# Gated networks of a two-block transformer: PSUM banks per network, weights ahead, the mean square's place, and who makes the low parts

## The chip, the core and the metric

The kernel runs on one core of one Trainium2 chip. The metric is the device time of one execution in microseconds (us); lower is better. Each core has TensorE (PE in the profile, its weight loads PEld), VectorE (DVE), ScalarE (ACT), GpSimd (POOL) and SyncE (SP, which here issues every DMA). TensorE writes its products to PSUM, 8 banks of 128 x 512 fp32; VectorE and ScalarE read them there.

## The reference

One sequence of 512 tokens of width 1024, in fp32, goes through two blocks. The first has a convolution and attention mixer, a cross attention to a memory of 256 rows and a gated FFN with a short convolution. The second has two layers, each a gated network, a mixer, and another gated network, and it is the second that the change touches:

```python
for i in range(2):
    h = rmsnorm_2(x, ffn1_norm[i])
    x = x + 0.5 * (silu(h @ w_gate1[i]) * (h @ w_up1[i])) @ w_down1[i]      # f10, f11
    h = rmsnorm_2(x, mix_norm[i])
    x = x + (pool_mixer(h) if i == 0 else mla_mixer(h))                     # pool, mla
    h = rmsnorm_2(x, ffn2_norm[i])
    x = x + 0.5 * (silu(h @ w_gate2[i]) * (h @ w_up2[i])) @ w_down2[i]      # f20, f21
```

rmsnorm_2 divides by the root of the mean square over the 1024 channels and multiplies by a gain. The hidden width is 2816, that is 22 tiles of 128.

## The kernel before

**Layout.** x lies transposed in SBUF, as 8 tiles of 128 channels x 512 tokens. Every operand of a product is split in two fp32r parts, a high part (a rounded copy made by ScalarE: wh, hxh, bh, th) and a low part (the rest, made by a subtraction: wl, hxl, bl, tl), and a product is three matmuls: high by high, low by high, high by low (`mm3`, lines 579 to 581; 1853 to 1855 in the block products). The normalisation is split as well: products work on x times the gain, and the division by the root is applied to the result, by multiplying with `rs`, a tile that holds the inverse root of every token.

**A gated network** (`block_tensor`, `block_scalar`, `block_vector`, `block_gpsimd`, one function for each engine, all in the same order of steps) runs over 22 hidden tiles in three rounds of 8, 8 and 6 (`ROUNDS_OF`). In a round it makes the gate and up product of each tile; then come 8 down products of 128 output channels over the round's tiles, each of which is scaled (`y`, line 2117) and added to x (line 2120). The first three tiles of the network are the opening: plain products over all 8 input tiles. The very first is a `linear_pair`: gate and up of tile 0 together, so that split k of the input is used by both, in the order of k. Most later tiles use seven products of half the depth and half the width in place of eight (`block_product`, steps UP_LEFT to S4, with sums of weights from `sum_step` and sums of inputs from `turned_sums_vector`); tiles 5, 10, 13 and 18 are plain. The last two steps of a round's last tile stand between the first pieces of the down products. One step of this list is `s` in the loops, and `which1`, `which2` are the steps one and two before it.

**Weights.** SyncE fetches units of weights into four raw slots (three outside these networks), in one written-out order; ScalarE makes wh (line 517) and VectorE wl (line 526) of each unit, in that order too. `weights_ahead(step, e, i, halves)` makes all units that lie within so many half slots behind unit i; a down unit takes two halves, and wh and wl have 8 halves in these networks, 6 elsewhere. A unit can be made only when the unit that held its slot is done on TensorE.

**The mean square.** While the last down products of the network before run, ScalarE squares the new x tiles (line 640) and GpSimd adds the squares (line 645). In the opening TensorE sums over channels (`square_sums`, line 654 or 662), VectorE takes the mean (`mean_square`, line 670), GpSimd its inverse root (`inverse_root`, line 677), TensorE spreads it over the partitions (`spread_rows`, line 687) and ScalarE keeps it as `rs` (`keep_rows`, line 694). `spread_rows` stands behind the up product of tile 1, in f10 behind the gate product of tile 2 (f10 is in the list `LATE`); TensorE goes on in its order only when the root is there. `gate_plain_vector` (line 2017) then multiplies the gate products by `rs`, which frees their banks.

**Banks.** A `Ring` deals out banks in turn; `take` gives the next bank and the name of the use that must have been freed. Banks 5 and 6 serve the small sums and rows. `wide` is a ring of the other six (0 to 4, and 7), with which the pool stage works; the mla stage begins with the ring of banks 0 to 4. The gated networks have rings of their own, the same for all four: a_banks (0, 1) for the gate, c_banks (2, 3) for up and sums, b_banks (4, 7) for one of the block products and for tile 2 of the opening, down_banks (4, 7, 0, 2).

**Low parts of the gated tiles.** `join_blocks` or `join_plain_vector` makes a gated tile on VectorE, ScalarE makes its high part bh (`h_high_scalar`, line 1971), and GpSimd its low part bl (`h_low`, line 2029); the down products read both.

Each engine works in its own written order and waits for semaphores; an instruction that waits holds up all behind it on its engine.

Of the kernel before, what the change touches and what calls it, by code (L numbers as in the profile page):

```python
# [267 lines left out]
def build(nc, wts, xT, memT, pos, cols, ident_d, perm_d, rope_d, pool_d, mask_d, out):  # L268
    with ExitStack() as ctx:
# [1526 lines left out]
        a_banks, c_banks, b_banks = Ring(banks[0:2]), Ring(banks[2:4]), Ring([banks[4], banks[7]])  # L1796
        down_banks = Ring([banks[i] for i in (4, 7, 0, 2)])
# [26 lines left out]
        def block_product(e, nm, c, which):  # L1824
            i = part_no[(nm, c), which]
            h, lo = weights_of(i)
            if which == UP_LEFT:
                b, old = a_banks.take((nm, "a", c))
                e.wait_ge(*sig.at(old))
            elif which == S2:  # L1830
                b = a_banks.of((nm, "a", c))
                e.wait_ge(*sig.at(("kept", nm, c, UP_LEFT)))
            elif which == S3:
                b = a_banks.of((nm, "a", c))
                e.wait_ge(*sig.at(("kept", nm, c, S2)))
            elif which == GATE_RIGHT:
                b = a_banks.of((nm, "a", c))
                e.wait_ge(*sig.at(("kept", nm, c, S3)))
            elif which == UP_RIGHT:
                b, old = b_banks.take((nm, "b", c))  # L1840
                e.wait_ge(*sig.at(old))
            elif which == S1:
                b, old = c_banks.take((nm, "c", c))
                e.wait_ge(*sig.at(old))
            else:
                b = c_banks.of((nm, "c", c))
                e.wait_ge(*sig.at(("gate right", nm, c)))
# [10 lines left out]
        def half_product(e, nm, c, which):  # L1858
            i = part_no[(nm, c), which]
            top = which in (GATE_TOP, UP_TOP)  # L1860
            ring, name = (a_banks, (nm, "a", c)) if which in (GATE_TOP, GATE_LOW) else (c_banks, (nm, "c", c))
# [5 lines left out]
        def opening_product(e, nm, c, which):  # L1867
# [3 lines left out]
            if which == GATE:  # L1871
                g, old_g = gate_ring(c).take((nm, "a", c))
                e.wait_ge(*sig.at(old_g))
            if which == UP or c == 0:
                p, old_p = up_ring(c).take((nm, "c", c))
# [20 lines left out]
        def down_step(e, nm, rnd, m, ks):  # L1896
            c0, n = ROUNDS_OF[rnd]
            i = down_unit(nm, rnd, m)
            b, (h, lo) = down_banks.of((nm, "bank", rnd, m)), weights_of(i)
# [7 lines left out]
        def block_tensor(e, nm):  # L1907
            for rnd, (c0, n) in enumerate(ROUNDS_OF):
# [7 lines left out]
                for m in range(2):  # L1916
                    _, old = down_banks.take((nm, "bank", rnd, m))
# [7 lines left out]
                for m in range(2, KC):  # L1925
                    _, old = down_banks.take((nm, "bank", rnd, m))
# [30 lines left out]
        def keep_scalar(e, nm, c, which):  # L1957
# [3 lines left out]
            e.activation(t[:, :], a_banks.of((nm, "a", c))[:, LEFT], ACT.Copy).then_inc(*sig.up("sum_kept", ("kept", nm, c, which)))  # L1961
# [11 lines left out]
        def up_left_vector(e, nm, c):  # L1973
# [4 lines left out]
            e.tensor_tensor(t[:, LEFT], b_banks.of((nm, "b", c))[:, LEFT], kept_turn.of((nm, "kept", c, UP_LEFT))[:, :], ALU.add) \  # L1978
                .then_inc(*sig.up("block_made", ("up left", nm, c), ("free", (nm, "b", c)), ("free", (nm, "kept", c, UP_LEFT))))

        def gate_right_vector(e, nm, c):
# [4 lines left out]
            e.tensor_tensor(t[:, RIGHT], c_banks.of((nm, "c", c))[:, LEFT], kept_turn.of((nm, "kept", c, S3))[:, :], ALU.add) \  # L1986
                .then_inc(*sig.up("block_made", ("gate right", nm, c), ("free", (nm, "kept", c, S3))))

        def gate_scaled_vector(e, nm, c):
# [5 lines left out]
            e.tensor_tensor(t[:, LEFT], a_banks.of((nm, "a", c))[:, LEFT], rs[:, LEFT], ALU.mult) \  # L1995
                .then_inc(*sig.up("block_made", ("gate", nm, c), ("free", (nm, "a", c))))

        def up_right_vector(e, nm, c):
# [3 lines left out]
            e.tensor_tensor(t[:, RIGHT], c_banks.of((nm, "c", c))[:, LEFT], kept_turn.of((nm, "kept", c, S2))[:, :], ALU.add) \  # L2002
# [9 lines left out]
        def gate_plain_vector(e, nm, c):  # L2012
# [4 lines left out]
            e.tensor_tensor(t[:, :], gate_ring(c).of((nm, "a", c))[:, :], rs[:, :], ALU.mult) \  # L2017
                .then_inc(*sig.up("block_made", ("gate", nm, c), ("free", (nm, "a", c))))

        def join_plain_vector(e, nm, c):  # L2020
# [3 lines left out]
            e.tensor_tensor(g[:, :], up_ring(c).of((nm, "c", c))[:, :], g[:, :], ALU.mult) \  # L2024
# [13 lines left out]
        def block_scalar(e, nm, ended, next_nm, next_gain):  # L2038
            weights_ahead(high, e, U_OF[nm] - 1)
            for rnd in range(3):  # L2040
# [25 lines left out]
                for m in range(KC):  # L2066
                    weights_ahead(high, e, down_unit(nm, rnd, m), 4)
# [3 lines left out]
        def block_vector(e, nm, next_nm, next_gain):  # L2071
            weights_ahead(low, e, U_OF[nm] - 1)
            for rnd in range(3):
                order = tile_order(rnd)
                for s in range(len(order) + 1):
                    (c, which), (c1, which1) = (step_of(order, s - n) for n in range(2))
                    if which1 == S3:
                        gate_right_vector(e, nm, c1)
                    if which:
# [6 lines left out]
                    if rnd == 0 and s == (3 if nm in LATE else 2):  # L2086
# [1165 lines left out]
```

## Time and profile before

| | us |
|---|---|
| median of 3 runs | 2576.35 (2576.18 to 2578.07) |
| the profiled execution | 2575.47 |
| its span, first to last instruction | 2574.1 |
| TensorE busy | 2485.6 (97%) |
| VectorE busy | 1743.2 (68%) |
| ScalarE busy | 1126.4 (44%) |
| GpSimd busy | 529.4 (21%) |

The busy times are sums over one profiled execution; the span lies 1.37 us inside that execution's time. In the rows below a timeline row gives the start in us from the span's start, the duration, engine, line and operation, out<-in by the program's names with partitions x elements, and in brackets the engine's idle time just before it and what ended that. Bank tiles are named main (banks 0 to 2), score (3, 4), turn (5, 6) and out (7).

### The profile page before, as it was taken

The numbers are of one execution on the slowest core, as the hardware profiler recorded it, in microseconds if no ns is written. First come the engines' busy times: TensorE is split into PE (matmuls) and PEld (weight loads), VectorE is DVE, ScalarE is ACT, GpSimd is POOL, SyncE is SP. The second block draws the span as 40 slices with busy tenths as digits, with TensorE's granted clock in tenths as the row PEclk, the third lists the DMA queues.
The fourth block names the chain that finished last, engine by engine and source line by source line (L and its number), as shares of the span: only waits on it lengthen the run. The fifth ranks groups of instructions, "written<-read, shape, count | busy, mean of one in ns | idle before, by whom it ended". The sixth has DMA issues, their size and how long they took to land.

```text
span 2574.1 us, 34915 instructions
## 1 busy us (share of the span) xinstructions
PE 2485.6 (97%) x13802; PEld 2142.7 (83%) x13802; DVE 1743.2 (68%) x2659; ACT 1126.4 (44%) x1915; POOL 529.4 (21%) x389
## 2 busy tenths in 40 slices
PE   8999999999999999998999998999999999899999
PEld 7767777888887989887889896989887888698988
DVE  5896656665537867676858676777776666677776
ACT  4485443444323534344435344434343554453433
POOL 3672404222203101022101011101011431110100
PEclk9999999999999999998999999999999999999999
DMA  4212312332232323222233332323222111232323
GB/s 170 74 42 66 99 41 82 99 97 92 96 94 80 107 91 107 91 78 68 92 95 110 96 93 88 107 91 107 90 90 83 46 50 59 73 107 91 107 90 99
DMA packets 66514, 227.66 MB, mean 88 GB/s; under 512 B 7216, under 2 KB 8752, under 8 KB 66352
## 3 DMA queue, kind: packets, MB, share of 16 engines
q1 hardware_dynamic: 66352, 225.44, 27.6%
q8 instruction: 110, 1.80, 0.3%
q14 instruction: 52, 0.43, 0.1%
HBM read 223.31 MB, written 2.10 MB: 88 GB/s over the span
## 4 chain that ended last, share of the span: by engine, by line
PE 82%; DVE 11%; ACT 3%; issue 3%; POOL 1%; DMA 1%; SPq 0%; DVEq 0%; ACTq 0%; POOLq 0%
PE main L579 12%; PE main L580 11%; PE main L581 11%; PE main L1855 6%; PE main L1854 6%; PE main L1853 6%; PE score L579 5%; PE score L580 4%; PE score L581 4%; DVE wl L526 2%; PE out L579 2%; PE out L580 2%; PE out L581 2%; PE score L1853 2%; PE score L1855 2%
## 5 line engine op out<-in xcount | busy, mean ns | idle before, releaser
L526 DVE TENSOR_TENSOR wl<-raw,wh 128x512 fp32r<-128x512 f32 (+2 forms) x523 | 551.5, 1059 | 287.0 <-ACT wh L517 285.5
L517 ACT ACTIVATE wh<-raw 128x512 fp32r<-128x512 f32 (+2 forms) x523 | 425.4, 829 | 468.7 <-PE main L581 272.1
L2029 POOL TENSOR_TENSOR bl<-tmp,bh 128x512 fp32r<-128x512 f32 x88 | 135.9, 1545 | 1067.9 <-ACT bh L1971 1067.9
L579 PE MATMUL main<-hxh,wh 128*128 128x512 f32 x808 | 323.1, 400 | 33.2 <-DVE tmp L2117 7.7
L580 PE MATMUL main<-hxl,wh 128*128 128x512 f32 x808 | 318.3, 394 | 0.0
L581 PE MATMUL main<-hxh,wl 128*128 128x512 f32 x808 | 317.6, 393 | 0.0
L1855 PE MATMUL main<-th,wl 128*128 128x256 f32 x840 | 237.7, 283 | 0.0
L1854 PE MATMUL main<-tl,wh 128*128 128x256 f32 x840 | 237.7, 283 | 0.0
L1853 PE MATMUL main<-th,wh 128*128 128x256 f32 x840 | 237.6, 283 | 0.0
L579 PEld LDWEIGHTS main<-hxh,wh 128*128 128x128 f32 x808 | 153.9, 190 | 73.6 <-DVE x L3035 8.5
L645 POOL TENSOR_TENSOR acc<-acc,sq 128x512 f32<-128x512 f32 (+1 forms) x88 | 126.1, 1433 | 398.2 <-ACT sq L640 392.9
L517 ACT ACTIVATE wh<-sum 128x512 fp32r<-128x512 f32 x240 | 145.0, 622 | 118.4 <-DVE sum L552 90.4
L526 DVE TENSOR_TENSOR wl<-sum,wh 128x512 fp32r<-128x512 f32 x240 | 171.4, 727 | 25.3 <-ACT wh L517 22.2
L581 PEld LDWEIGHTS main<-hxh,wl 128*128 128x128 f32 x808 | 153.8, 190 | 33.1
L580 PEld LDWEIGHTS main<-hxl,wh 128*128 128x128 f32 x808 | 154.1, 191 | 29.2
L1853 PEld LDWEIGHTS main<-th,wh 128*128 128x128 f32 x840 | 161.2, 192 | 1.1
L1854 PEld LDWEIGHTS main<-tl,wh 128*128 128x128 f32 x840 | 161.2, 192 | 1.1
L1855 PEld LDWEIGHTS main<-th,wl 128*128 128x128 f32 x840 | 161.2, 192 | 0.0
L579 PE MATMUL main<-bh,wh 128*128 128x512 f32 x352 | 137.7, 391 | 3.0 <-DVE wl L526 3.0
L581 PE MATMUL main<-bh,wl 128*128 128x512 f32 x352 | 137.0, 389 | 0.0
L580 PE MATMUL main<-bl,wh 128*128 128x512 f32 x352 | 137.0, 389 | 0.0
L579 PE MATMUL score<-hxh,wh 128*128 128x512 f32 x304 | 120.6, 397 | 1.4 <-DVE wl L526 1.3
(507 smaller groups left out, 6103.9 us busy)
## 6 DMA issues: line engine op xcount, KB each, us to landing
raw<-in_wts SPq DMA_DIRECT2D x375, 512.0 KB, 3.5
raw<-in_wts SPq DMA_DIRECT2D x52, 384.0 KB, 3.1
x<-in_xT SPq DMA_DIRECT2D x4, 512.0 KB, 7.3
out<-x SPq DMA_DIRECT2D x8, 256.0 KB, 2.0
memx<-in_memT SPq DMA_DIRECT2D x1, 1024.0 KB, 9.7
raw<-in_wts SPq DMA_DIRECT2D x4, 256.0 KB, 2.6
band<-in_pool SPq DMA_DIRECT2D x1, 768.0 KB, 5.1
rope<-in_rope SPq DMA_DIRECT2D x1, 512.0 KB, 7.2
```

What stands on the lines that cost most here:

```text
L517: e.activation(halves_of(wh, i), src, ACT.Copy).then_inc(*sig.up("weight_high", ("high", i)))
L526: e.tensor_tensor(halves_of(wl, i), src, f(halves_of(wh, i)), ALU.subtract) \
L579: e.matmul(o, ah, bh, start=start, stop=False)
L580: e.matmul(o, ah, bl, start=False, stop=False)
L581: return e.matmul(o, al, bh, start=False, stop=stop)
L645: e.tensor_tensor(acc[:, 0:n], acc[:, 0:n], sq_turn(nm).of(("sq", nm, k))[:, 0:n], ALU.add) \
L1853: e.matmul(b[:, LEFT], h[:, k, :], mh, start=first and k == 0, stop=False, skip_group_check=not first)
L1854: e.matmul(b[:, LEFT], h[:, k, :], ml, start=False, stop=False, skip_group_check=not first)
L1855: made = e.matmul(b[:, LEFT], lo[:, k, :], mh, start=False, stop=k == 3, skip_group_check=not first)
L2029: e.tensor_tensor(bl[:, c % 8, :], tile_turn.of((nm, "gate", c))[:, :], f(bh[:, c % 8, :]), ALU.subtract) \
```

## The change

Six things are altered.

- Each network calls `lay_banks` when TensorE comes to it. It takes the six banks of `wide` from the place where that ring stands, w0 to w5: w0 and w2 for the gate, w1 and w3 for up and sums, w4 and w5 for the third ring, and w4, w5, w0, w1 for the down products. Then it moves `wide` on by two. For f11 and f21 the place is set first, to the slots 2 and 3. The fixed shifts of `wide` and `mainb` at the end of a network go.
- In the down loops weights are made 6 halves ahead, not 4, and the sums of weights 8 halves ahead, not 6.
- `mean_square` in the opening stands at the head of step 3 (step 4 in f10); before it stood inside step 2 (step 3 in f10), behind the weights and ahead of `turned_sums_vector` and `turned_low_vector` of that step.
- `gate_plain_vector` of tiles 0 and 1 stands ahead of the weights of step 5, not behind them.
- `h_low` goes from GpSimd to VectorE, three steps behind S4 or two behind UP_LOW, and in steps 8 to 10 for the opening's tiles.
- `split_low` of the next stage's input tile m - 1 stands behind the addition to x of tile m, where that of tile m stood.

```diff
-        a_banks, c_banks, b_banks = Ring(banks[0:2]), Ring(banks[2:4]), Ring([banks[4], banks[7]])
-        down_banks = Ring([banks[i] for i in (4, 7, 0, 2)])
+        rings, FIRST_BANK = {}, {"f11": 2, "f21": 3}
+
+        def lay_banks(nm):
+            if nm in FIRST_BANK:
+                wide.pass_over((FIRST_BANK[nm] - wide.n) % 6)
+            w = [wide.slots[(wide.n + j) % 6] for j in range(6)]
+            rings[nm] = Ring([w[0], w[2]]), Ring([w[1], w[3]]), Ring(w[4:6]), Ring(w[4:6] + w[0:2])
+            wide.pass_over(2)
+
+        def gate_banks(nm):
+            return rings[nm][0]
+
+        def sum_banks(nm):
+            return rings[nm][1]
+
+        def up_banks(nm):
+            return rings[nm][2]
+
+        def down_banks(nm):
+            return rings[nm][3]
+
         kept_turn, tile_turn = Ring(kept_slots), Ring(tmp_slots)
         LEFT, RIGHT = slice(0, Q), slice(Q, 2 * Q)
         TURNED = {S1: 0, S2: 1, GATE_RIGHT: 2, S3: 3}
 
-        def gate_ring(c):
-            return b_banks if c == OPENING - 1 else a_banks
-
-        def up_ring(c):
-            return b_banks if c == OPENING - 1 else c_banks
+        def gate_ring(nm, c):
+            return up_banks(nm) if c == OPENING - 1 else gate_banks(nm)
+
+        def up_ring(nm, c):
+            return up_banks(nm) if c == OPENING - 1 else sum_banks(nm)
...
-                b, old = a_banks.take((nm, "a", c))
+                b, old = gate_banks(nm).take((nm, "a", c))
...
         def block_tensor(e, nm):
+            lay_banks(nm)
             for rnd, (c0, n) in enumerate(ROUNDS_OF):
...
-            wide.pass_over(2 * FT + (3 if nm == "f11" else 0))
-            mainb.pass_over(KC + (1 if nm == "f21" else 0))
...
-                    weights_ahead(high, e, down_unit(nm, rnd, m), 4)
+                    weights_ahead(high, e, down_unit(nm, rnd, m))
                     if rnd == 2 and next_nm:
                         split_high(e, next_nm, m, next_gain, ("x", nm, m))
...
-                for s in range(len(order) + 1):
-                    (c, which), (c1, which1) = (step_of(order, s - n) for n in range(2))
+                for s in range(len(order) + 4):
+                    (c, which), (c1, which1), (c2, which2), (c3, which3) = (step_of(order, s - n) for n in range(4))
                     if which1 == S3:
                         gate_right_vector(e, nm, c1)
+                    if rnd == 0 and s == (4 if nm in LATE else 3):
+                        mean_square(e, nm, 1.0 / D)
+                    if rnd == 0 and s == 5:
+                        gate_plain_vector(e, nm, 0)
+                        gate_plain_vector(e, nm, 1)
                     if which:
                         weights_ahead(sum_weights, e, part_of(nm, c, which), AHEAD + 3)
                         weights_ahead(low, e, part_of(nm, c, which))
...
                         turned_sums_vector(e, nm, 0)
                         turned_sums_vector(e, nm, 1)
                         turned_low_vector(e, nm, 0)
-                    if rnd == 0 and s == (3 if nm in LATE else 2):
-                        mean_square(e, nm, 1.0 / D)
                     if rnd == 0 and 2 <= s < 5:
                         if s < 4:
                             turned_sums_vector(e, nm, s)
                         turned_low_vector(e, nm, s - 1)
-                    if rnd == 0 and s == 5:
-                        gate_plain_vector(e, nm, 0)
-                        gate_plain_vector(e, nm, 1)
                     if rnd == 0 and s == 6:
                         gate_plain_vector(e, nm, 2)
                     if rnd == 0 and 6 <= s < 9:
...
                         gate_plain_vector(e, nm, c)
                     elif which == UP_LOW:
                         join_plain_vector(e, nm, c)
+                    if rnd == 0 and 8 <= s < 11:
+                        h_low(e, nm, s - 8)
                     if which1 == S4:
                         join_blocks(e, nm, c1)
+                    if which3 == S4:
+                        h_low(e, nm, c3)
+                    if which2 == UP_LOW:
+                        h_low(e, nm, c2)
                 for m in range(KC):
-                    weights_ahead(sum_weights, e, down_unit(nm, rnd, m), AHEAD)
-                    weights_ahead(low, e, down_unit(nm, rnd, m), 4)
+                    weights_ahead(sum_weights, e, down_unit(nm, rnd, m), AHEAD + 2)
+                    weights_ahead(low, e, down_unit(nm, rnd, m))
                     y, old = tile_turn.take((nm, "y", rnd, m))
                     e.wait_ge(*sig.at(old))
                     e.wait_ge(*sig.at(("unit", down_unit(nm, rnd, m))))
-                    e.scalar_tensor_tensor(y[:, :], down_banks.of((nm, "bank", rnd, m))[:, :], 0.5, rs[:, :], ALU.mult, ALU.mult) \
+                    e.scalar_tensor_tensor(y[:, :], down_banks(nm).of((nm, "bank", rnd, m))[:, :], 0.5, rs[:, :], ALU.mult, ALU.mult) \
                         .then_inc(*sig.up("y_scaled", ("y", nm, rnd, m), ("free", (nm, "bank", rnd, m)), *([("free", ("rs", nm))] if (rnd, m) == (2, KC - 1) else [])))
                     e.wait_ge(*sig.at(("y", nm, rnd, m)))
                     e.tensor_tensor(x[:, m, :], x[:, m, :], y[:, :], ALU.add) \
                         .then_inc(*sig.up("x_even", ("x", nm, m) if rnd == 2 else ("x", nm, rnd, m), ("free", (nm, "y", rnd, m))))
-                    if rnd == 2 and next_nm:
-                        split_low(e, next_nm, m, next_gain)
+                    if rnd == 2 and next_nm and m:
+                        split_low(e, next_nm, m - 1, next_gain)
+            if next_nm:
+                split_low(e, next_nm, KC - 1, next_gain)
...
         def block_gpsimd(e, nm, next_nm):
             inverse_root(e, nm)
-            for c in range(FT):
-                h_low(e, nm, c)
```

The other places only name the new rings (`gate_banks(nm)` for a_banks, `sum_banks(nm)` for c_banks, `up_banks(nm)` for b_banks, `down_banks(nm)`).

## Rows read from the trace of the kernel before

**Rows 1.** Busy time by stretch, the four bodies of the networks, summed.

```profile
sum 1175.00, PE 1173.86 PEld 1072.96 DVE 847.27 ACT 503.76 POOL 136.07; mean PE 293.46 PEld 268.24 DVE 211.82 ACT 125.94 POOL 34.02
```

**Rows 2.** Timeline of TensorE at the seams: start, duration, [idle before, ended by].

```profile
1163.98 0.39 PE L579 MATMUL main<-wh,hxh 128*128 128x256 f32 x1 [0.72 <-DVE tmp L2117]
...
1170.61 0.34 PE L662 MATMUL turn<-ones,acc 128*128 128x1 f32 x1 [4.94 <-ACT sq L640]
...
1205.61 0.76 PE L579 MATMUL main<-hxh,wh 128*128 128x512 f32 x1 [5.33 <-DVE x L2209]
...
1574.69 0.76 PE L579 MATMUL main<-hxh,wh 128*128 128x512 f32 x1 [6.41 <-DVE tmp L2117]
...
1931.89 0.50 PE L579 MATMUL main<-hxh,wh 128*128 128x512 f32 x1 [1.29 <-DVE tmp L2117]
...
1936.37 0.79 PE L579 MATMUL main<-hxh,wh 128*128 128x512 f32 x1 [3.51 <-DVE wl L526]
...
2213.26 0.79 PE L579 MATMUL main<-hxh,wh 128*128 128x512 f32 x1 [7.35 <-DVE x L3035]
```

**Rows 3.** Stretches: us, busy and (count) of each engine, PEclk, DMA share, GB/s.

```profile
836.97:842.00 5.03, 5.03 (x24) 4.23 (x25) 5.00 (x7) 2.58 (x4) 0.00 (x0) 1.00 0.01 3
...
1170.61:1179.94 9.33, 9.33 (x44) 9.33 (x45) 3.34 (x9) 4.36 (x8) 1.02 (x1) 0.50 0.40 153
...
1234.68:1237.96 3.28, 3.28 (x10) 2.80 (x11) 3.28 (x6) 1.06 (x1) 0.00 (x0) 0.50 0.34 135
...
sum 28.06, PE 28.06 PEld 24.19 DVE 14.61 ACT 12.93 POOL 7.03; mean PE 5.61 PEld 4.84 DVE 2.92 ACT 2.59 POOL 1.41
```

**Rows 4.** Timeline of TensorE in last down products, first and last of twelve.

```profile
1144.39 0.47 PE L579 MATMUL score<-bh,wh 128*128 128x512 f32 x1 [0.51 <-DVE wl L526]
...
1926.27 0.47 PE L579 MATMUL main<-bh,wh 128*128 128x512 f32 x1 [0.50 <-DVE wl L526]
```

**Rows 5.** Timelines of ScalarE and VectorE: last square and splits.

```profile
1169.86 0.61 ACT L640 ACTIVATE sq<-x 128x512 f32<-128x512 f32 x1
...
1576.10 0.75 DVE L716 SCALAR_TENSOR_TENSOR hxl<-x,colsb,hxh 128x512 fp32r<-128x512 f32 x1 [0.79 <-ACT hxh L708]
...
2213.99 0.75 DVE L716 SCALAR_TENSOR_TENSOR hxl<-x,colsb,hxh 128x512 fp32r<-128x512 f32 x1 [0.79 <-ACT hxh L708]
```

**Rows 6.** Timeline of TensorE at spread_rows in the four openings.

```profile
836.97 0.29 PE L687 MATMUL turn<-ident,stat 128*128 128x128 f32 x1 [2.82 <-POOL stat L677]
...
1234.68 0.45 PE L687 MATMUL turn<-ident,stat 128*128 128x128 f32 x1 [3.75 <-POOL stat L677]
...
1599.64 0.27 PE L687 MATMUL turn<-ident,stat 128*128 128x128 f32 x1
...
2241.86 0.48 PE L687 MATMUL turn<-ident,stat 128*128 128x128 f32 x1 [3.56 <-POOL stat L677]
```

**Rows 7.** Timeline of VectorE in f20's opening.

```profile
1230.56 0.69 DVE L552 TENSOR_TENSOR sum<-raw 128x512 f32<-128x512 f32 x1 [3.91 <-DMA raw<-in_wts]
...
1233.10 0.15 DVE L670 TENSOR_SCALAR stat<-turn 128x4 f32<-128x4 f32 x1
...
1236.08 0.68 DVE L552 TENSOR_TENSOR sum<-raw,raw 128x512 f32<-128x512 f32 x1
```

**Rows 8.** Timeline of TensorE behind the openings of f10 and f11.

```profile
843.99 0.39 PE L1853 MATMUL main<-hxh,wh 128*128 128x256 f32 x1 [0.92 <-DVE tmp L2017]
...
846.39 0.39 PE L1853 MATMUL score<-hxh,wh 128*128 128x256 f32 x1 [0.70 <-DVE tmp L2017]
...
1613.76 0.39 PE L1853 MATMUL score<-hxh,wh 128*128 128x256 f32 x1 [0.72 <-DVE tmp L2017]
```

**Rows 9.** Groups: xcount | busy us, mean ns | idle; one VectorE row.

```profile
L2029 POOL TENSOR_TENSOR bl<-tmp,bh 128x512 fp32r<-128x512 f32 x88 | 135.9, 1545 | 1067.9 <-ACT bh L1971 1067.9
...
L2009 DVE TENSOR_TENSOR tmp<-tmp,tmp 128x512 f32<-128x512 f32 x60 | 41.3, 688 | 2.5
...
849.51 1.79 DVE L526 TENSOR_TENSOR wl<-sum,wh 128x512 fp32r<-128x512 f32 x1
```

More of the change, by code:

```diff
@@ L1860, in half_product @@
             top = which in (GATE_TOP, UP_TOP)
-            ring, name = (a_banks, (nm, "a", c)) if which in (GATE_TOP, GATE_LOW) else (c_banks, (nm, "c", c))
+            ring, name = (gate_banks(nm), (nm, "a", c)) if which in (GATE_TOP, GATE_LOW) else (sum_banks(nm), (nm, "c", c))
             if top:
@@ L1898, in down_step @@
             i = down_unit(nm, rnd, m)
-            b, (h, lo) = down_banks.of((nm, "bank", rnd, m)), weights_of(i)
+            b, (h, lo) = down_banks(nm).of((nm, "bank", rnd, m)), weights_of(i)
             e.wait_ge(*sig.at(("low", i)))
@@ L1916, in block_tensor @@
                 for m in range(2):
-                    _, old = down_banks.take((nm, "bank", rnd, m))
+                    _, old = down_banks(nm).take((nm, "bank", rnd, m))
                     e.wait_ge(*sig.at(old))
@@ L1925, in block_tensor @@
                 for m in range(2, KC):
-                    _, old = down_banks.take((nm, "bank", rnd, m))
+                    _, old = down_banks(nm).take((nm, "bank", rnd, m))
                     e.wait_ge(*sig.at(old))
                     down_step(e, nm, rnd, m, range(n))
-            wide.pass_over(2 * FT + (3 if nm == "f11" else 0))
-            mainb.pass_over(KC + (1 if nm == "f21" else 0))
         def left_copy_scalar(e, nm, k):
@@ L1960, in keep_scalar @@
             e.wait_ge(*sig.at(("unit", part_no[(nm, c), which])))
-            e.activation(t[:, :], a_banks.of((nm, "a", c))[:, LEFT], ACT.Copy).then_inc(*sig.up("sum_kept", ("kept", nm, c, which)))
+            e.activation(t[:, :], gate_banks(nm).of((nm, "a", c))[:, LEFT], ACT.Copy).then_inc(*sig.up("sum_kept", ("kept", nm, c, which)))
         def silu_scalar(e, nm, c):
@@ L1985, in gate_right_vector @@
             e.wait_ge(*sig.at(("unit", part_no[(nm, c), S1])))
-            e.tensor_tensor(t[:, RIGHT], c_banks.of((nm, "c", c))[:, LEFT], kept_turn.of((nm, "kept", c, S3))[:, :], ALU.add) \
+            e.tensor_tensor(t[:, RIGHT], sum_banks(nm).of((nm, "c", c))[:, LEFT], kept_turn.of((nm, "kept", c, S3))[:, :], ALU.add) \
                 .then_inc(*sig.up("block_made", ("gate right", nm, c), ("free", (nm, "kept", c, S3))))
@@ L1994, in gate_scaled_vector @@
             e.wait_ge(*sig.at(("unit", part_no[(nm, c), GATE_RIGHT])))
-            e.tensor_tensor(t[:, LEFT], a_banks.of((nm, "a", c))[:, LEFT], rs[:, LEFT], ALU.mult) \
+            e.tensor_tensor(t[:, LEFT], gate_banks(nm).of((nm, "a", c))[:, LEFT], rs[:, LEFT], ALU.mult) \
                 .then_inc(*sig.up("block_made", ("gate", nm, c), ("free", (nm, "a", c))))
@@ L2001, in up_right_vector @@
             e.wait_ge(*sig.at(("kept", nm, c, S2)))
[L2002 removed]
+            e.tensor_tensor(t[:, RIGHT], sum_banks(nm).of((nm, "c", c))[:, LEFT], kept_turn.of((nm, "kept", c, S2))[:, :], ALU.add) \
                 .then_inc(*sig.up("block_made", ("up", nm, c), ("free", (nm, "c", c)), ("free", (nm, "kept", c, S2))))
```

22 lines of the change are left out of this document (11 added, 11 removed).

## The prediction, made before the changed kernel was run

> **What bounds the kernel now.** I read the busy times by stretch first. In the four stretches that hold the bodies of the gated networks f10, f20, f11 and f21, TensorE is busy 1173.86 of 1175.00 us and VectorE 847.27 us, 72% [rows 1]. Nothing that this change does on VectorE, ScalarE or GpSimd can shorten those bodies, since the matmuls stay the same in number and size. What is left is TensorE's idle time at the seams: where one network ends and the next stage begins, in the last down product, and in each opening. So I next read TensorE's timeline at each seam, where the bracket gives the idle time and what ended it [rows 2], and after that the granted clock of the stretches behind long waits [rows 3].
>
> The reader is to see two things there. The seams cost 0.72 + 4.94 + 5.33 + 6.41 + 1.29 + 3.51 + 7.35 = 29.55 us of idle time. And behind five of them TensorE ran at a granted clock of 0.50, the lower of its two levels (1.2 and not 2.4 GHz), for 28.06 us, which is 14.0 us more than the same work takes at the upper level. The kernel's 2.82 us wait was followed by a clock of 1.00, its 3.75 us wait by 0.50 [rows 3, 6].
>
> **Banks.** In before.py the rings are fixed: down_banks ends on banks 0 and 2, and the next opening takes its first pair from a_banks and c_banks (0 to 3). So f11's first pair waits for the scaled y of the last down product (L2117), f20's for the last pooled x (L2209), f21's for the last x of the attention (L3035); the pool and mla stages also wait for L2117 [rows 2]. With lay_banks each network continues the six-bank ring. Working the ring through: f10 gets 4, 7, 0, 1, 2, 3, the pool stage then starts on bank 0; f20 gets 4, 7, 0, 1, 2, 3; f11 2, 3, 4, 7, 0, 1; f21 3, 4, 7, 0, 1, 2. Each down ring is the last two of these and then the first two, so its last two tiles (m = 6, 7) lie in w0 and w1, and the next stage opens on banks that were freed two tiles earlier. For f20 that is the banks of pooled tiles 2 and 3 instead of 7; for f21 banks 3 and 4 instead of one of the output product's; for mla banks 0 and 1, freed by m = 4, 5. Inside a network the order of reuse is as before.
>
> What is late next is the normalised input, split k of `normed`. A pair takes k in order, six matmuls each; 24 matmuls, four of them small, take 5.03 us at the upper clock [rows 3], so at least 0.21 us each, so split 7 is wanted no earlier than 7 x 1.26 = 8.8 us after the start. In before, counted from the end of TensorE's previous work (the wait's end less its length), the last split ended 8.6 us later at f11 (1576.85 - 1568.28) and 8.8 us at f21 (2214.74 - 2205.91) [rows 2, 5]. Both come in time even unchanged; f20 and mla have the same chain behind a last x. In f20 and f11 split_low now also runs one tile behind x, so VectorE no longer stands waiting for ScalarE before the next y. I take the waits of f20, f11, mla and f21 as gone, 23.9 us, and keep 0.1 for the weights of f21's second pair. From below the price is 0, from above two VectorE passes of 0.69 us [rows 9] for each pair whose last split comes late, 5.6 us in all.
>
> At the pool stage the wait for the sum of squares remains in part. Its last square ended 1170.47, 7.2 us after the last down product (1163.98 - 0.72) [rows 2, 5]. In the new order, three units ahead, the weights of the third pool unit stand before the last y and wait for that product's slot: wh, wl, then y, x, hxh and the square, one behind the other. Three ScalarE passes at the square's 0.61 us [rows 5] and three on VectorE at 0.69 [rows 9] are 3.9 us. TensorE has pool map to do from 1163.98 to 1165.67 (1170.61 - 4.94), 1.7 us, so 2.2 stay of 5.66: 3.4 gained.
>
> The clock: with those waits gone or under 2.82 us, I take the 14.0 us back whole. That is 4.7 at the pool stage (9.33 us at 0.50) and 9.3 at the other four [rows 3]. The bounds are 9.3, if the pool stage stays low, and 14.0.
>
> **Weights three units ahead.** In the last down product of f10, f20 and f11 each of the tiles 4 to 7 waits 0.47 to 0.56 us for wl; twelve waits [rows 4], 6.0 us. `weights_ahead` with 6 halves makes each one tile earlier, 18 matmuls or 3.8 us; there are four slots, so its slot is free when the tile before the current one is done. These waits go: 6.0 gained. The sums of weights, two halves earlier as well, are the same instructions in VectorE's idle time. Units 428, 429 and 579, 580 for the next openings are then also ready before the product ends, which takes mla's 3.51 us wait, put down to wl [rows 2]; it stands in the 23.9. Fetches are issued as their slots free, one tile earlier, in the same order on SP's queue; the band and position loads still wait for the last down unit.
>
> **Mean square.** By its place in the order it becomes later. Before, in step s = 2 (s = 3 in f10), mean_square stood behind the weights and ahead of turned_sums(2) and turned_low(1). Now it stands at the head of the following step, behind both. In f20 the mean square ended at 1233.25 and the next step began at 1236.08 [rows 7], so it comes 2.8 us later. GpSimd's root and TensorE's spread_rows (L687) hang on it directly; TensorE already waits there 2.82 us in f10, 3.75 in f20, 3.56 in f21 and nothing in f11 [rows 6]. Nothing ahead of it gets shorter: in f20 VectorE stands 3.91 us for a fetch (L552) that is issued only after the weights of the preceding unit, and that order stays.
>
> So the spread waits become 5.6, 6.6, 2.8 and 6.4. Some is given back: VectorE has the same work up to gate_plain_vector (L2017), for whose bank TensorE waits next. f10's 0.92 + 0.70 us and f11's 0.72 are absorbed, since VectorE runs there without a break; in f20 and f21 the work before it starts from TensorE's own unit, so these stay [rows 8]. Moving gate_plain 0 and 1 ahead of the weights frees the first bank sooner but gate_plain 2, with the same work ahead of it, no sooner: nothing gained. Sum of the delays: 1.2 + 2.8 + 2.1 + 2.8 = 8.9 us. The clock adds 2.3 in f10, whose wait crosses from 2.82 to 5.6, and 0.7 each in f20 and f21, whose low stretch grows from 3.28 us towards the 4.7 us that the four long waits have in the mean ((28.06 - 9.33) / 4, half of it lost): 3.7. Cost 12.6; bounds 0 (all hidden) and 15.
>
> **Low parts on VectorE.** h_low, 88 times 1.545 us on GpSimd, becomes 88 tensor_tensor of 128x512 on VectorE; the like of it there is 0.69 us [rows 9], so 60.7 us of VectorE in all. It is placed one step behind ScalarE's h_high, so it finds its input ready; behind the last tile of a round VectorE stands some 0.7 us for ScalarE, with weights for three units made. TensorE wants that h only six k steps after S4 in the shortest round, 18 matmuls or 3.8 us. The cover is VectorE's 28% of idle time: cost 0. Without that cover it would be up to 60.7. No row shows these instructions on VectorE, so the bounds are 0 and 60.7; a gain is excluded, since TensorE waits nowhere for bl. I take 0, as 72% + 5% leaves a fifth of it idle, and weights run six halves ahead. GpSimd's turn for add_square comes no later.
>
> In the trace a 128x512 wl beside h_low took 1.79 us, where the like takes 0.69 [rows 9]; 88 times that difference is 97 us given back for 60.7 taken. The Trainium skill (SBUF — State Buffer, section "SBUF: two separate sides") says that VectorE instructions with two SBUF inputs and GpSimd instructions take one shared pair of ports as an exclusive lock, the other side waiting the whole instruction; by that rule up to 136 us would be given back. By row and by rule the sum stays 2541, for VectorE is not the bound; what moves is the second rival's chance, 0.08 by the 72% alone, 0.04 with VectorE relieved.
>
> **Sum.** Seams 23.9 - 0.1 + 3.4 = 27.2; clock 14.0; weights 6.0; together 47.2 gained, 12.6 lost: 34.6 net. The profiled execution took 2575.47 us, 1.37 outside its span; 2575.47 - 34.6 = 2540.9. The median shown is 0.9 above that execution, so 2541.8; I say 2541, between the two.
>
> **Rivals.** *The mean square's delay is hidden.* If VectorE reaches it earlier, through openings that begin with earlier fetched weights, the 12.6 go: 2529. Against it: the fetch in f20 is issued from within the opening [rows 7], and in f10 VectorE runs up to it without a break.
> *VectorE becomes the bound, and the kernel slower.* h_low stands in VectorE's order with weights queued behind it; each one that falls on TensorE's path costs 0.69 us. If all 88 did: 2541 + 60.7 = 2602. It turns slower once 51 of them do (35 / 0.69). For it: the openings, where VectorE runs without a break. Against it: 72% [rows 1].
> *The clock stays low.* Short waits remain at the pool stage, and the longer ones in the openings may hold the lower level for longer. If the 14 us don't come back: 2555.
> *Only one wait takes another's place.* If the new banks leave each pair waiting for splits as long as before, only the 6.0 are gained and the 12.6 are lost: 2582. Against it are the split times above; a half effect gives about 2560.
>
> **How the numbers follow.** Forecast 0.66 (2535 to 2548), hidden mean square 0.10, low clock 0.11, waits exchanged 0.07 (a part of it slower), VectorE bound 0.04, less than 2525 0.02. The range goes from the hidden mean square to the low clock: 2529 to 2556. A measurement of this kernel can tell about 0.2% (5 us) from no change. Faster: 0.66 + 0.10 + 0.11 + 0.02 and about half of the exchanged waits, 0.92; same 0.03; slower 0.05.
>
> **What would show it.** Right: f20, f11, mla and f21 begin within 0.5 us of the end of the work before, at a clock of 1.00; no wl waits in the last down products; spread_rows waits of 5 to 7 us in f10, f20 and f21 and nearly 3 in f11; 88 bl instructions on VectorE near 0.7 us. Wrong: spread waits of the old length, matmuls that wait for hxl or for bl, or VectorE near 90% in a body.

## The result, and the profile after

The changed kernel took 2560.89 us in the median of four runs (2558.99 to 2562.03), beside 2576.31 for the kernel before on the same chip: a ratio of 0.9938, interval 0.9921 to 0.9955. It is faster by 15.4 us. The forecast was 2541 with a range of 2529 to 2556, so the sign was right, and the gain was less than half of the 34.6 us forecast. The profiled execution took 2561.11 us, with a span of 2559.8.

First the bodies of the four networks, summed over stretches as in [rows 1], with the busy time of each engine behind its name:

```profile
sum 1133.00, PE 1133.00 PEld 1035.30 DVE 808.96 ACT 481.53 POOL 1.29; mean PE 283.25 PEld 258.83 DVE 202.24 ACT 120.38 POOL 0.32
```

TensorE is still busy throughout, VectorE 71% (72% before), so the bodies aren't the place to look. TensorE's timeline at the seams stands beside [rows 2]. The first row is the pool map, which begins as the last down product of f10 ends; behind it come the square sums, the first matmul of f20, the first matmul on the second weights of f11's and of mla's first pair, the first matmul of f21, and the first of its third product:

```profile
1164.68 0.28 PE L579 MATMUL main<-wh,hxh 128*128 128x256 f32 x1
...
1174.87 0.34 PE L662 MATMUL turn<-ones,acc 128*128 128x1 f32 x1 [8.60 <-ACT sq L640]
...
1204.21 0.45 PE L579 MATMUL score<-hxh,wh 128*128 128x512 f32 x1
...
1570.41 0.79 PE L579 MATMUL score<-hxh,wh 128*128 128x512 f32 x1 [3.23 <-DVE wl L526]
...
1929.54 0.50 PE L579 MATMUL main<-hxh,wh 128*128 128x512 f32 x1 [3.23 <-DVE wl L526]
...
2196.86 0.39 PE L579 MATMUL score<-hxh,wh 128*128 128x512 f32 x1
...
2208.27 0.50 PE L579 MATMUL out<-hxh,wh 128*128 128x512 f32 x1 [0.37 <-DVE wl L526]
```

The two waits for a bank alone went as forecast: f20 begins without one (5.33 before), and so does f21 (7.35 before), with 0.37 for weights later in its opening. But the wait for the last square grew from 4.94 (5.66 with the 0.72 ahead of it) to 8.60 us, where 2.2 was forecast, and f11 and mla, which begin without a wait, each stand 3.23 us for the wl of their second weights three matmuls later, where 0 was forecast. Next, TensorE at the spread of the rows, beside [rows 6], and the longest of its waits for a gated tile, beside [rows 8]:

```profile
840.44 0.45 PE L687 MATMUL turn<-ident,stat 128*128 128x128 f32 x1 [5.92 <-POOL stat L677]
...
1234.04 0.45 PE L687 MATMUL turn<-ident,stat 128*128 128x128 f32 x1 [6.90 <-POOL stat L677]
...
1251.35 0.39 PE L1872 MATMUL main<-hxh,wh 128*128 128x256 f32 x1 [2.25 <-DVE tmp L2035]
...
1598.38 0.29 PE L687 MATMUL turn<-ident,stat 128*128 128x128 f32 x1 [2.87 <-POOL stat L677]
...
2226.50 0.47 PE L687 MATMUL turn<-ident,stat 128*128 128x128 f32 x1 [6.10 <-POOL stat L677]
```

5.92, 6.90, 2.87 and 6.10 us, where 5.6, 6.6, 2.8 and 6.4 were forecast: the mean square comes later, as worked out. Last the clock. These are all the stretches from f10 on in which TensorE worked at a granted clock of 0.50, two of the seven rows and their sum, and one stretch at 1.00; the columns are those of [rows 3]:

```profile
1174.87:1183.86 8.99, 8.99 (x42) 8.99 (x43) 3.41 (x8) 3.62 (x7) 1.02 (x1) 0.50 0.02 5
...
1570.41:1576.39 5.98, 5.98 (x14) 4.72 (x15) 4.32 (x6) 2.19 (x3) 1.28 (x1) 0.50 0.27 90
...
sum 40.40, PE 40.40 PEld 35.54 DVE 25.47 ACT 12.08 POOL 5.83; mean PE 5.77 PEld 5.08 DVE 3.64 ACT 1.73 POOL 0.83
...
1929.54:1935.50 5.96, 5.96 (x26) 4.96 (x27) 4.29 (x6) 2.19 (x3) 1.29 (x1) 1.00 0.39 144
```

The same sum for the kernel before, over its nine stretches from f10 on:

```profile
sum 41.19, PE 41.19 PEld 34.93 DVE 23.38 ACT 17.54 POOL 10.48; mean PE 4.58 PEld 3.88 DVE 2.60 ACT 1.95 POOL 1.16
```

40.40 us of matmuls at the lower level against 41.19: next to nothing (0.4 us) was given back, where half of 28.06, less 3.7, was forecast.

### The profile page after: what moved, and what is told of

Read it like the earlier page. It is cut to its first block, busy times and chain, and to the rows that moved or that the text cites. A ratio compares the mean times of both kernels' runs of the same rounds, so it can differ in the third digit from the quotient of the medians.

```text
span 2559.8 us, 34937 instructions
## 1 busy us (share of the span) xinstructions
PE 2483.0 (97%) x13802; PEld 2147.2 (84%) x13802; DVE 1732.4 (68%) x2747; ACT 1128.6 (44%) x1915; POOL 393.8 (15%) x301
## 4 chain that ended last, share of the span: by engine, by line
PE 45%; DVE 3%; ACT 1%; issue 1%; POOL 0%; DMA 0%; DVEq 0%; ACTq 0%; POOLq 0%
PE main L579 5%; PE main L580 5%; PE main L581 5%; PE score L579 3%; PE score L580 3%; PE score L581 3%; PE score L1874 2%; PE score L1873 2%; PE score L1872 2%; PE main L1872 2%; PE main L1874 2%; PE main L1873 2%; PE out L1874 1%; PE out L1873 1%; PE out L1872 1%
## 5 line engine op out<-in xcount | busy, mean ns | idle before, releaser
L579 PE MATMUL main<-hxh,wh 128*128 128x512 f32 x712 | 283.6, 398 | 11.0 <-DVE wl L526 4.7
L580 PE MATMUL main<-hxl,wh 128*128 128x512 f32 x712 | 280.1, 393 | 0.0
L581 PE MATMUL main<-hxh,wl 128*128 128x512 f32 x712 | 279.7, 393 | 0.0
L580 PE MATMUL score<-hxl,wh 128*128 128x512 f32 x336 | 132.6, 395 | 0.0
L581 PE MATMUL score<-hxh,wl 128*128 128x512 f32 x336 | 132.1, 393 | 0.0
L1874 PE MATMUL score<-th,wl 128*128 128x256 f32 x436 | 123.8, 284 | 0.0
L1873 PE MATMUL score<-tl,wh 128*128 128x256 f32 x436 | 123.8, 284 | 0.0
L1872 PE MATMUL score<-th,wh 128*128 128x256 f32 x436 | 123.8, 284 | 0.0
L579 PE MATMUL score<-bh,wh 128*128 128x512 f32 x308 | 119.9, 389 | 0.0
L580 PE MATMUL score<-bl,wh 128*128 128x512 f32 x308 | 119.9, 389 | 0.0
```

The lines of the kernel that those rows point to most:

```text
L579: e.matmul(o, ah, bh, start=start, stop=False)
L580: e.matmul(o, ah, bl, start=False, stop=False)
L581: return e.matmul(o, al, bh, start=False, stop=stop)
L1872: e.matmul(b[:, LEFT], h[:, k, :], mh, start=first and k == 0, stop=False, skip_group_check=not first)
L1873: e.matmul(b[:, LEFT], h[:, k, :], ml, start=False, stop=False, skip_group_check=not first)
L1874: made = e.matmul(b[:, LEFT], lo[:, k, :], mh, start=False, stop=k == 3, skip_group_check=not first)
```

## Experiments

All nine were timed with the kernel before beside them. "Wait" means TensorE's idle time ahead of a matmul.

| edit | median us | ratio to before (interval) |
|---|---|---|
| the changed kernel | 2560.9 | 0.9938 (0.9921 to 0.9955) |
| 1. it, loop cut | 2542.6 | 0.9867 (0.9852 to 0.9882) |
| 2. it, mean square back | 2543.4 | 0.9872 (0.9859 to 0.9886) |
| 3. it, both | 2529.5 | 0.9817 (0.9803 to 0.9830) |
| 4. it, low parts on GpSimd | 2562.7 | 0.9947 (0.9934 to 0.9959) |
| 5. before, banks alone | 2556.5 | 0.9923 (0.9911 to 0.9935) |
| 6. before, three ahead alone | 2573.9 | 0.9988 (0.9979 to 0.9996) |
| 7. before, loop cut alone | 2556.2 | 0.9921 (0.9908 to 0.9935) |
| 8. as 3, mean square earlier | 2528.4 | 0.9815 (0.9802 to 0.9829) |
| 9. as 8, third gate tile earlier | 2519.4 | 0.9781 (0.9767 to 0.9794) |

**The loop.** The reason for the square's 8.60 us stands in the last down product of f10. This is the timeline of all engines over one tile, TensorE's rows left out, and at the end the last y and the last square:

```profile
1153.71 0.68 DVE L2141 SCALAR_TENSOR_TENSOR tmp<-out,rs 128x512 f32<-128x512 f32 x1
...
1154.43 0.69 DVE L2144 TENSOR_TENSOR x<-x,tmp 128x512 f32<-128x512 f32 x1
...
1155.15 0.72 ACT L708 ACTIVATE hxh<-x,colsb 128x512 fp32r<-128x512 f32 x1 [2.81 <-DVE x L2144]
...
1155.79 0.62 ACT L640 ACTIVATE sq<-x 128x512 f32<-128x512 f32 x1
...
1156.31 0.83 ACT L517 ACTIVATE wh<-raw 128x768 fp32r<-128x768 f32 x1
...
1156.48 1.30 POOL L645 TENSOR_TENSOR acc<-acc,sq 128x512 f32<-128x512 f32 x1 [3.50 <-ACT sq L640]
...
1157.17 1.42 DVE L526 TENSOR_TENSOR wl<-raw,wh 128x768 fp32r<-128x768 f32 x1 [1.38 <-ACT wh L517]
...
1158.52 0.68 DVE L2141 SCALAR_TENSOR_TENSOR tmp<-main,rs 128x512 f32<-128x512 f32 x1
...
1172.04 0.68 DVE L2141 SCALAR_TENSOR_TENSOR tmp<-out,rs 128x512 f32<-128x512 f32 x1
...
1174.11 0.61 ACT L640 ACTIVATE sq<-x 128x512 f32<-128x512 f32 x1
```

Read it from 1153.71 as a ring: y, x 0.72 later, ScalarE's hxh at 1155.15, the square behind it, then wh for a later tile, which stands behind them in ScalarE's order, then wl on VectorE, which waits 1.38 us for wh, and only then the next y at 1158.52, behind wl in VectorE's order. One turn is 4.81 us, and no step of it waits for TensorE. TensorE's own tile is shorter; these are the first matmuls of two tiles in turn:

```profile
1144.28 0.39 PE L579 MATMUL out<-bh,wh 128*128 128x512 f32 x1
...
1148.36 0.39 PE L579 MATMUL main<-bh,wh 128*128 128x512 f32 x1
```

4.08 us. The products of the first two tiles end 0.7 us apart, the second at 1140.20, while the second y comes a whole turn behind the first, at 1144.13: VectorE is 3.9 us behind already. It falls 0.7 us further behind with each of the next three tiles and 0.4 with each of the last three (their wl is 128x512 and a turn takes 4.5 us), and the last y starts at 1172.04, 7.36 us after the product ended. The kernel before has the same ring (two y in turn on VectorE, then TensorE's first matmul of a tile):

```profile
1149.00 0.68 DVE L2117 SCALAR_TENSOR_TENSOR tmp<-main,rs 128x512 f32<-128x512 f32 x1
...
1153.84 0.68 DVE L2117 SCALAR_TENSOR_TENSOR tmp<-score,rs 128x512 f32<-128x512 f32 x1
...
1149.22 0.47 PE L579 MATMUL out<-bh,wh 128*128 128x512 f32 x1 [0.47 <-DVE wl L526]
```

4.84 us; there TensorE was held to the ring's pace by the waits for wl (1144.39 in [rows 4] to 1149.22 is 4.83 us), so those waits were where the ring showed. With weights three ahead TensorE leaves the ring behind and meets it again at the seam.

**1. The loop cut.** In the last round wl goes behind x.

```diff
-                    weights_ahead(low, e, down_unit(nm, rnd, m))
+                    if rnd < 2:
+                        weights_ahead(low, e, down_unit(nm, rnd, m))
                     y, old = tile_turn.take((nm, "y", rnd, m))
...
+                    if rnd == 2:
+                        weights_ahead(low, e, down_unit(nm, rnd, m))
                     if rnd == 2 and next_nm and m:
                         split_low(e, next_nm, m - 1, next_gain)
```

> The changed kernel, with the low parts of the weights made behind y and x of a tile in the last down product, not ahead of them. Theory L (a closed loop y, x, hxh, square, wh, wl and the next y takes 4.8 us a tile, TensorE 4.1, so VectorE falls behind by 0.7 us in each tile and the seams pay): the wait for the last square falls from 8.6 us to 1 to 2, the waits of 3.23 us at f20 to f11 and f11 to mla go to under 0.3, the stretches at half clock behind the first two go; 7 + 6.5 + up to 10 us: 2537 to 2545. Rival D (the weights of the next openings are late because the slots they go to come free with the last tiles): the two waits of 3.2 us stay, and the time is within 4 us of 2561. Rival S (the last y to square chain is itself that long): the square's wait stays at 8 us.

18.3 us faster than the changed kernel. Timelines of VectorE (a wl, and the last y of f10) and of TensorE (pool map, square sums, first matmul of f11):

```profile
1151.95 0.95 DVE L526 TENSOR_TENSOR wl<-raw,wh 128x768 fp32r<-128x768 f32 x1
...
1166.93 0.69 DVE L2142 SCALAR_TENSOR_TENSOR tmp<-out,rs 128x512 f32<-128x512 f32 x1 [1.40 <-PE out L581]
...
1166.66 0.28 PE L579 MATMUL main<-wh,hxh 128*128 128x256 f32 x1
...
1169.77 0.24 PE L662 MATMUL turn<-ones,acc 128*128 128x1 f32 x1 [1.52 <-ACT sq L640]
...
1558.33 0.39 PE L579 MATMUL main<-hxh,wh 128*128 128x512 f32 x1
```

The last y starts 0.27 us after the product's end (before the cut 7.36), the square's wait is 1.52, f11 and mla begin with no wait. Theory L holds; D and S don't. The waits account for 7.1 + 6.5 = 13.6 us of the 18.3. The profiled execution, 2546.3, is the slowest of the four and gained 14.8; the four lie between 2540.6 and 2546.3 us at mean clocks of 0.992 and 0.989, so the rest goes with the clock that an execution was granted.

**2. The mean square at its old place.**

```diff
-                    if rnd == 0 and s == (4 if nm in LATE else 3):
-                        mean_square(e, nm, 1.0 / D)
...
+                    if rnd == 0 and s == (3 if nm in LATE else 2):
+                        mean_square(e, nm, 1.0 / D)
                     if rnd == 0 and 2 <= s < 5:
                         if s < 4:
                             turned_sums_vector(e, nm, s)
```

> The changed kernel, with the mean square back where it stood, behind the weights of step 2 (3 in f10) and ahead of the turned sums. Theory M (its new place costs what the prediction said, by delay and clock 12.6 us): the waits ahead of the spread of the rows fall from 5.9, 6.9, 2.9 and 6.1 us to about 2.8, 3.8, 0 and 3.6, the half clock behind f10's goes; 2546 to 2550. Rival H (the openings are longer for another reason, the low parts on VectorE or the banks): the waits stay within 1 us of their length and the time within 4 us of 2561. Rival N (what the mean square gives back the first gated tiles lose, since VectorE has the same work before them): the gate waits grow by 2 to 3 us in each network; 2555 to 2561.

17.5 us faster: the waits fell as theory M says, and the time lies under its 2546 to 2550. TensorE's waits at the spread in f10, at f10's gated tile and at the spread in f20:

```profile
838.29 0.29 PE L687 MATMUL turn<-ident,stat 128*128 128x128 f32 x1 [2.81 <-POOL stat L677]
...
847.70 0.39 PE L1872 MATMUL main<-hxh,wh 128*128 128x256 f32 x1 [1.86 <-DVE tmp L2035]
...
1226.30 0.45 PE L687 MATMUL turn<-ident,stat 128*128 128x128 f32 x1 [3.50 <-POOL stat L677]
```

The spread's waits are near those of [rows 6] again (2.75 in f21, none in f11): 21.79 us became 9.06. Some of N is there too: the gated tiles' waits rose from 0.62, 2.25, 0.62 and 0.62 to 1.86, 2.25, 1.18 and 1.31, 2.5 us. The other 7 us fit the clock: behind the spreads of f10 and f21 and at f11, where the changed kernel had 5.50 + 5.25 + 5.98 us at 0.50, the stretches run at 1.00 here (838.29:842.00, 2210.84:2215.00, 1562.11:1566.00); half of that, less a new stretch of some 3 us at 0.50 at mla, is 7 us, an estimate.

**3. Both.**

> Both edits together. If L and M hold and add, as they lie at different places: 2523 to 2532. If the half clock of one seam depends on the other, up to 8 us more.

31.4 us faster than the changed kernel, as expected, and 4 less than the two apart. The waits add up: the square's is 1.52 as in run 1, f11 and mla have none, the spread's are 9.17 and the gated tiles' 6.57 as in run 2. So it is the clock's share that doesn't.

**4. The low parts back on GpSimd.**

```diff
-                    if rnd == 0 and 8 <= s < 11:
-                        h_low(e, nm, s - 8)
...
-                    if which3 == S4:
-                        h_low(e, nm, c3)
-                    if which2 == UP_LOW:
-                        h_low(e, nm, c2)
...
         def block_gpsimd(e, nm, next_nm):
             inverse_root(e, nm)
+            for c in range(FT):
+                h_low(e, nm, c)
```

> The changed kernel, with the low parts of the gated tiles back on GpSimd. Theory C (VectorE has room, so the move was worth nothing on TensorE's path): within 3 us of the changed kernel's 2561, no wait of TensorE over 0.3 us for bl in either. Rival P (GpSimd's work slows VectorE's in the openings and the last product): wl instructions of 1.8 us beside it as before, 4 to 10 us slower. Rival V (VectorE was filled by it in the openings): 3 to 8 us faster.

The intervals overlap: the move can't be told from no change, as C said. VectorE's groups of the changed kernel, over all four networks (count | busy, mean ns | idle), against [rows 9]:

```profile
L526 DVE TENSOR_TENSOR wl<-raw,wh 128x512 fp32r<-128x512 f32 x248 | 170.3, 693 | 24.7 <-ACT wh L517 23.4
...
L526 DVE TENSOR_TENSOR wl<-sum,wh 128x512 fp32r<-128x512 f32 x240 | 161.0, 687 | 29.4 <-ACT wh L517 26.4
...
L2047 DVE TENSOR_TENSOR bl<-tmp,bh 128x512 fp32r<-128x512 f32 x88 | 60.3, 685 | 8.4 <-ACT bh L1989 8.4
```

and the same two groups of the kernel before:

```profile
L526 DVE TENSOR_TENSOR wl<-raw,wh 128x512 fp32r<-128x512 f32 x248 | 201.6, 823 | 15.0 <-ACT wh L517 14.3
...
L526 DVE TENSOR_TENSOR wl<-sum,wh 128x512 fp32r<-128x512 f32 x240 | 171.4, 727 | 25.3 <-ACT wh L517 22.2
```

60.3 us of bl came to VectorE, and 31.3 + 10.4 = 41.7 us went from these two groups of wl, which no longer run beside GpSimd's bl. Others shortened too: in all VectorE was busy 1743.2 us before and 1732.4 after, with bl, so 71.1 us came back; in this run, with bl on GpSimd again, it is 1747.3, so the move alone gave back 75.2. It relieved VectorE, and no time came of it.

**5 to 7. Parts on the kernel before.** The banks alone:

> The kernel before, with the new banks alone. Theory L: the waits for a bank go (5.33 us at f20, 7.35 at f21), and at f11 and mla the wait for y turns into one for wl or hxl, 3 to 5 us at f11 and about 3.5 at mla, as the loop of the last down product sets when these are made; 2553 to 2560. The prediction's working (splits and weights come in time at all four): all four waits go but that for mla's weights, 20 us and 9 of clock: 2546 to 2549. Rival (one wait takes another's place): 2570 to 2577.

20.9 us faster, as theory L has it, and more than the whole change. f20's and f21's waits for a bank are gone; these are the square sums and the second half of f11's and mla's first pairs:

```profile
1171.25 0.34 PE L662 MATMUL turn<-ones,acc 128*128 128x1 f32 x1 [5.53 <-ACT sq L640]
...
1566.73 0.80 PE L579 MATMUL score<-hxh,wh 128*128 128x512 f32 x1 [4.05 <-DVE wl L526]
...
1927.10 0.79 PE L579 MATMUL main<-hxh,wh 128*128 128x512 f32 x1 [4.05 <-DVE wl L526]
```

The 4.05 us are waits for wl, with 0.75 and 0.74 for another ahead of each pair: with free banks, the ring's weights are late next. Three units ahead alone (edit: the 4 taken out of `weights_ahead` in the down product, on both engines, and the sums at `AHEAD + 2`):

> The kernel before, with the weights of the last down product three units ahead and nothing else. Theory L: the twelve waits of 0.5 us go, and the same 6 us come back at the seams behind, since y, x, hxh, square, wh and wl still run in a loop of 4.8 us a tile: 2574 to 2578. The prediction's term: 6.0 us gained and nothing lost: 2570.

3.4 us faster, between the two. Pool map, square sums, f11 and mla:

```profile
1169.47 0.58 PE L579 MATMUL main<-wh,hxh 128*128 128x256 f32 x1 [3.65 <-DVE tmp L2117]
...
1176.11 0.34 PE L662 MATMUL turn<-ones,acc 128*128 128x1 f32 x1 [3.71 <-ACT sq L640]
...
1579.65 0.77 PE L579 MATMUL main<-hxh,wh 128*128 128x512 f32 x1 [9.85 <-DVE tmp L2117]
...
1937.64 0.80 PE L579 MATMUL main<-hxh,wh 128*128 128x512 f32 x1 [4.72 <-DVE tmp L2117]
```

The twelve waits are gone and 9.85 stands for 6.41, 3.65 + 3.71 for 0.72 + 4.94, 4.72 for 4.80: 5.1 us came back at the seams. Nothing came back at mla, so L's "the same 6 us" was somewhat too much. (The traced execution, 2578.2 us, is the slowest of eleven; the lowest is 2569.6.) The loop cut alone, weights two ahead:

> The kernel before, weights two units ahead as they were, but the low parts made behind y and x of a tile in the last down product. Theory L: the twelve waits for wl go although the weights are no further ahead, the last y comes within 1.5 us of the end of the product, and the waits behind it shrink (square 4.94 to 1 to 2, f11 6.41 to 1 to 2, mla 1.29 + 3.51 to 1 to 2); 15 to 19 us and some clock: 2550 to 2562. Rival D (depth decides): the twelve waits stay or grow, 2574 to 2580.

21.2 us faster. One short wait in each product is left of the four (the first row), and the square's wait is as short as with three ahead:

```profile
1140.93 0.47 PE L579 MATMUL main<-bh,wh 128*128 128x512 f32 x1 [0.65 <-DVE wl L526]
...
1164.52 0.24 PE L662 MATMUL turn<-ones,acc 128*128 128x1 f32 x1 [1.52 <-ACT sq L640]
```

f11 waits 0.90 + 0.88 us and mla 2.04, where the kernel before waits 6.41 and 4.80. Not all is gain: f20's wait for a bank, 5.33 before, is 6.89, and the pool stage has a new wait of 1.39 us for a wl. So it was the order on VectorE, not the depth, that held TensorE.

**8 and 9. Further along the same way.** The mean square at the head of its old step, ahead of the weights; then also `gate_plain_vector(e, nm, 2)` at the head of step 6.

> The changed kernel with the loop cut, and with the mean square one place further up: at the head of step 2 (3 in f10), ahead of that step's weights. In the run with the loop cut and the old place TensorE's sums of f20 were there at 1209.4 us, VectorE stood 3.67 us for a fetch behind, and made the mean square at 1217.09. Theory M2 (the spread of the rows waits only for VectorE's order): the waits of 2.8, 3.5 and 2.9 us go to about 1, 0 and 0, and half clock behind them too; 2518 to 2524, against 2529.5. Rival N2 (VectorE's row of work up to the third gated tile is the limit by now): the waits of TensorE for the gated tiles, 1.86, 2.25, 1.18 and 1.28 us, grow by as much; 2527 to 2530.

1.1 us under run 3, intervals overlapping: rival N2 holds, M2 doesn't. Spread of f10, and gated tiles of f10 and f20:

```profile
836.56 0.29 PE L687 MATMUL turn<-ident,stat 128*128 128x128 f32 x1 [1.24 <-POOL stat L677]
...
847.58 0.58 PE L1872 MATMUL main<-hxh,wh 128*128 128x256 f32 x1 [3.25 <-DVE tmp L2035]
...
1233.06 0.57 PE L1872 MATMUL main<-hxh,wh 128*128 128x256 f32 x1 [3.31 <-DVE tmp L2035]
```

The spread waits only 1.24 us in f10 and nowhere else, but the gated tile's wait in f10 grew from 1.86 to 3.25 us, f20 has 1.45 + 3.31 us (its last row) for 2.25 and f21 0.86 + 3.32 for 1.28. In sum the spread's waits fell by 7.9 us and the gated tiles' grew by 6.8: VectorE's row of work is the limit by then.

> The same, and the scaled third gate tile (gate_plain 2) at the head of its step, ahead of that step's weights, of which five instructions of 0.68 us stand ahead of it. Theory N2: that takes the waits for the gated tiles down to under 1 us; 2517 to 2524, and 3 to 6 us under the kernel without it. Rival W (the weights put behind are then late themselves): waits for wl appear in their place and the time is within 2 us of the kernel without it.

9.0 us less, where 3 to 6 were expected. The third gated tile in f10 and f20:

```profile
845.01 0.58 PE L1872 MATMUL main<-hxh,wh 128*128 128x256 f32 x1 [2.04 <-DVE tmp L2035]
...
1229.38 0.38 PE L1872 MATMUL main<-hxh,wh 128*128 128x256 f32 x1 [2.11 <-DVE tmp L2035]
```

Its waits fell by 1.2 us in each, f11's and f21's by 1.2 each too, but not to under 1 us as N2 had it: 2.0 to 2.1 stay in f10, f20 and f21. The other 4 us were not placed; the mean clock rose from 0.992 to 0.994. No wl wait took their place. At 2519.4 us this version is 56 us faster than the kernel before and 41 faster than the change.

## Why the prediction was wrong

Its terms and what they measured (profiled executions; minus is a gain):

| term | forecast | measured |
|---|---|---|
| last down products | -6.0 | 12 x (4.84 - 4.08) = -9.1 |
| seams: pool, f20, f11, mla, f21 | -27.2 | +2.9 - 5.3 - 3.2 - 1.6 - 7.0 = -14.1 |
| mean square, net of the gated tiles' waits | +8.9 | +11.7 - 0.8 = +10.8 |
| granted clock | -10.3 | (40.40 - 41.19) / 2 = -0.4 |
| sum | -34.6 | -12.8; span 2574.1 to 2559.8 = -14.3 |

The 0.8 is the gated tiles' waits before, those of [rows 8] with 1.28 + 0.70 in f20 and 0.62 in f21, 4.94 in all, less the 4.11 of after (0.62 + 2.25 + 0.62 + 0.62). 1.5 us stay without a place.

**The step that failed** is at the seams: "2.2 stay of 5.66" at the pool stage, and the weights of the next openings at f11 and mla. The working saw weights, y, x, hxh and square in line "one behind the other", but counted that line once, at the last tile, from TensorE's end, and took the weights of the next openings as "ready before the product ends". It is a ring that every tile goes through, at 4.81 us against TensorE's 4.08. The waits for wl were therefore not a cost of their own that a deeper prefetch removes, but the place where the ring held TensorE; the 6.0 and the seams' gain were booked as if independent. Runs 1 and 7 show it: with the ring open the waits at all three seams are gone (1.52 at the square) or at most 2.04 us at either depth. The split times taken over from before hid this, since there TensorE had been slowed to the same ring: f11's last split ended 8.6 us after the product before, 11.9 after the change (1578.27 and 1566.33). No matmul waited for it, since the pair was held by its weights and a clock of 0.50. The price was 6.4 + 3.2 + 3.2 us of waits.

**The clock** is the second miss, 9.9 us. Most of it rested on the first: the 14.0 were to come back as waits vanished, and of the five stretches only f20's, mla's and f21's did; the pool stage's 8.99 and f11's 5.98 us stayed, half of which is 7.5. The changed kernel also put new ones behind the spread in f10 (5.50) and f20's gated tile (3.42), and longer ones behind the spread of f20 (4.43 for 3.28) and f21 (5.25 for 3.03). The part of the spreads is 4.4 us, where 3.7 was forecast; the gated tile's, 1.7, was not foreseen. At mla the wait stayed and yet the low stretch went, and that is luck: in run 2 the wait there is the same 3.23 us and is followed by 0.50.

**Right:** the banks free f20 and f21. The mean square's place costs what was worked out, 8.9 forecast and 10.8 measured, and run 2 gives it back. The low parts are worth nothing on the path (run 4) with 685 ns each, and VectorE is no bound in the bodies. "About 2560", the half effect of the exchanged waits, meets the time by luck: its pairs wait for splits, and no pair did. Nearer in kind is the low clock, 2555, which came almost whole, on top of the ring's waits.

## What to carry over

When a wait repeats in every tile, follow its releaser round until it closes on itself: if a ring of instructions in program order is longer than the tile, earlier data moves the wait to the end of the loop, and an order that opens the ring removes it. Don't take ready times over from a trace in which the engine you free was held to the same pace. And price a gain in granted clock only from waits that are sure to go: here 10.3 us of clock were booked, and 0.4 came.

## What the hardware showed

Two waits of 3.23 us, ahead of the same line and ended by the same wl line, were followed by different clocks: 0.50 at 1570.41 and 1.00 at 1929.54. In run 2 the same two waits of 3.23 us were followed by 1.00 in f11 and 0.50 in mla. The spread's 2.87 us in f11 was not followed by the lower level (1.00 from 1598.38 to 1602.00), f20's gated tile with 2.25 us was, from 1252.12 on. So the length of the one wait ahead doesn't tell the clock in these traces; what else does, no run here settles.

A 128x768 wl that began beside GpSimd's 1.30 us add took 1.42 us, in run 1, moved off that add, 0.95. So GpSimd's adds of squares lengthened the ring by some 0.5 us a tile; its first turn, which has no add, took 4.34 us (1139.79 to 1144.13). The Trainium skill (SBUF — State Buffer, section "SBUF: two separate sides") says that such VectorE instructions and GpSimd's take a shared pair of ports as a lock, with the other side waiting; the trace agrees in direction. Of the up to 136 us that the prediction worked out by that rule, and the 97 it worked out by one row, 75.2 were given back (run 4).
